# One block's V rows gathered by slot and summed on VectorE, in a streaming encoder step

## The diff under test

Block 7's V tiles are gathered by slot: a tile holds one slot of the block's 128 tokens, a token on each partition. VectorE adds each tile times its weight (one number per partition) to one of two sums in PSUM, even slots in one, odd in the other; the even sum begins with x1, and each of these instructions waits for the one before it. At the end the odd sum is copied to SBUF and added to the even one. The other blocks are as they were.

```diff
+BY_SLOT = 7
+        weight_s = cache_kT
+        slot_acc = [ps[:, i:i + 2, :].rearrange("p a n -> p (a n)") for i in (B_ACC, 2)]
...
-                        gather(order["v", n], v_table, v_idx[:, i, t:t + 1], landed, EXPERTS - 1)
+                        c = k if b == BY_SLOT else t
+                        gather(order["v", n], v_table, v_idx[:, i, c:c + 1], landed, EXPERTS - 1)
...
+                elif kind == "v" and b == BY_SLOT and k % QUAD == QUAD - 1:
+                    slots_summed(b, k // QUAD)
+
+            def slots_summed(v, q):
+
+                rows_of_v = await_quad(dve, quads_before(v) + q)
+                if q == 0:
+                    dve.wait_ge(x1_in, 16 * (v + 1))
+                for i, row in enumerate(rows_of_v):
+                    k = QUAD * q + i
+                    acc = slot_acc[k % 2]
+                    ch.settle()
+                    if k == 1:
+                        ch.put(v_.tensor_scalar(acc, row, weight_s[:, k:k + 1], None, ALU.mult))
+                    else:
+                        ch.put(v_.scalar_tensor_tensor(out=acc, in0=row, scalar=weight_s[:, k:k + 1],
+                                                       in1=acc if k else x1_v[:], op0=ALU.mult, op1=ALU.add),
+                               summed if i == QUAD - 1 and q < v_quads(v) - 1 else None)
+                if q == v_quads(v) - 1:
+                    ch.settle()
+                    ch.put(v_.tensor_copy(x1_v[:], slot_acc[1]))
+                    ch.settle()
+                    ch.put(v_.tensor_tensor(slot_acc[0], slot_acc[0], x1_v[:], ALU.add), summed)
...
+                if u == BY_SLOT:
+                    ch.settle()
+                    ch.put(v_.tensor_copy(weight_s[:], weight[:]))
                 dve.wait_ge(weightT_ready, u + 1)
+                if u == BY_SLOT:
+                    ch.settle()
+                    ch.put(v_.tensor_scalar(weight[:], weight[:], 0.0, float(EXPERTS), ALU.is_equal, ALU.mult))
+                    ch.settle()
+                    ch.put(v_.tensor_tensor(v_idx[:, i, :], u_idx[:, u % UBUF, :], weight[:], ALU.add), v_chosen)
+                    return
...
-                if kind == "v" and k % QUAD == QUAD - 1:
+                if kind == "v" and k % QUAD == QUAD - 1 and b != BY_SLOT:
                     quad(b, k // QUAD)
...
+                if q == 0 and v == BY_SLOT + 1:
+                    pe.wait_ge(summed, quads_before(v))
```

More of the change, by code:

```diff
@@ L787, in spread_out @@
                     act.wait_ge(cleared, 3)
+                if v >= BY_SLOT:
+                    ch.settle()
                 at = n % 2 * PIECE * 32
```

## The program it belongs to

```python
u = u_table[expert]                                   # expert: (tokens, 8 heads, 16)
hid = gelu(einsum('thkd,td->thk', u, xblk))
v = v_table[expert]
return einsum('thk,thkd->td', g * hid, v)             # added to x, then a last RMS norm
```

## Baseline

| | |
|---|---|
| median of 3 runs | 3202.22 us (3202.18 to 3204.33) |
| the profiled execution | 3198.99 us, span 3197.0 us |
| busy: PE, DVE, ACT, POOL | 1865.6, 1907.1, 349.5, 2157.5 us |
| U dots on DVE (L1096) | x1088, 1219 ns each |
| V products on PE (L1488) | x4352, 876 ns each |
| gathers on POOL (L715) | U x1088, 958 ns; V x1072, 1020 ns |

### Profiler output for the unedited kernel

How to read it: one execution, slowest core, us unless ns; L and a number is a source line. 1 busy time by engine, 2 the same in 40 slices (tenths; PEclk the granted TensorE clock), 3 DMA queues, 4 the chain that set the end, 5 groups by cost and what they waited for, 6 DMA issues and landing times. The chain is left out here.

```text
span 3197.0 us, 25249 instructions
## 1 busy us (share of the span) xinstructions
PE 1865.6 (58%) x7901; PEld 723.5 (23%) x7901; DVE 1907.1 (60%) x4622; ACT 349.5 (11%) x788; POOL 2157.5 (67%) x2190
## 2 busy tenths in 40 slices
PE   8976966855953377577634486569544333334537
PEld 4444412333320023233200123222100000000001
DVE  1499694589478845865576645765667544553120
ACT  2221111021100011201100101110000000000000
POOL 0156467666667776776677776776677777777766
PEclk9986977966976688778866698779766556556669
DMA  7699988999999899999989999999889999999887
GB/s 255 225 396 335 404 284 289 400 402 370 397 352 319 307 394 400 367 359 403 369 309 320 310 402 396 361 377 403 320 300 320 328 350 347 349 347 326 288 278 235
DMA packets 384902, 1094.69 MB, mean 342 GB/s; under 512 B 85528, under 2 KB 91296, under 8 KB 384768
## 3 DMA queue, kind: packets, MB, share of 16 engines
q0 software_dynamic: 314032, 952.56, 81.9%
q1 hardware_dynamic: 68272, 131.60, 11.3%
q10 hardware_dynamic: 2464, 8.91, 0.7%
HBM read 1273.98 MB, written 9.44 MB: 401 GB/s over the span
## 5 line engine op out<-in xcount | busy, mean ns | idle before, releaser
L1096 DVE CUSTOM_DVE_ANT_0 ring<-ring,ps 128x1024 f32<-128x1024 f32 x1088 | 1305.3, 1219 | 964.4 <-DMA ring<-in_peer_u_dram,u_idx 947.4
L1488 PE MATMUL ps<-ring,spread 128*32 128x512 f32 x4352 | 830.7, 876 | 1097.4 <-DMA ring<-in_peer_v_dram,v_idx 1093.6
L715 POOL DMA_INDIRECT ring<-in_peer_u_dram,u_idx x1088 | 1042.8, 958 | 507.7 <-issue 266.4
L715 POOL DMA_INDIRECT ring<-in_peer_v_dram,v_idx x1072 | 1093.1, 1020 | 410.4 <-issue 298.5
L1541 PE MATMUL ps<-wbuf,actT 128*128 128x512 f32 (+2 forms) x1536 | 667.9, 590 | 5.4 <-issue 2.7
L1488 PEld LDWEIGHTS ps<-ring,spread 128*32 128x32 f32 x4352 | 157.1, 140 | 1693.3 <-DMA ring<-in_peer_v_dram,v_idx 1031.5
L1541 PEld LDWEIGHTS ps<-wbuf,actT 128*128 128x128 f32 (+1 forms) x1536 | 280.5, 188 | 394.8 <-issue 390.2
L792 ACT COPY spread<-weightT 128x16 f32<-128x16 f32 x64 | 14.3, 223 | 892.5 <-PE ps L1488 855.4
L1155 DVE MAX8 work<-work 128x8 f32<-128x128 f32 (+3 forms) x432 | 80.2, 255 | 45.4 <-ACT work L1010 42.8
L1159 DVE FIND_INDEX8 work<-work 128x8 uint32<-128x128 f32 (+3 forms) x432 | 104.2, 262 | 0.0
L1096 DVE DVE_READ_ACCUMULATOR2_ANT hidden<- 128x1 f32 x1088 | 89.8, 83 | 0.0
(11 more groups left out here) (199 smaller groups left out, 1187.2 us busy)
## 6 DMA issues: line engine op xcount, KB each, us to landing
wbuf<-in_w_in_dram SPq DMA_DIRECT2D x55, 1024.0 KB, 11.7
wbuf<-in_peer_w_q_dram SPq DMA_DIRECT2D x40, 1024.0 KB, 11.7
wbuf<-in_w_out_dram SPq DMA_DIRECT2D x20, 1024.0 KB, 11.9
ring<-in_peer_u_dram,u_idx POOLq DMA_INDIRECT x1088, 6.6
ring<-in_peer_v_dram,v_idx POOLq DMA_INDIRECT x1072
x_v<-x_scratch ACTq DMA_DIRECT2D x8, 512.0 KB, 6.9
out_dram<-x_v ACTq DMA_DIRECT2D x8, 512.0 KB
x_in<-in_x_prompt_dram SPq DMA_DIRECT2D x7, 512.0 KB, 15.6
```

The costliest lines, as they stand in the source:

```text
L715: pool.indirect_dma_start(ring[:, at % RING, :], None, table, bass.IndirectOffsetOnAxis(ap=idx, axis=0), bounds_check=bound, oob_is_err=bo ...
L1096: ch.put(v_.tensor_tensor_reduce(out=row, in0=row, in1=ux_ps, scale=1.0, scalar=0.0, op0=ALU.mult, op1=ALU.add, accum_out=hidden[:, k:k + ...
L1488: mm = pe.matmul(ps[j:j + 32, B_ACC + c, :], spread[:, at:at + 32], tile[:, 512 * c:512 * c + 512], start=(t % 32 == 0), stop=(t % 32 == 3 ...
```

## Expected

It took VectorE to bound the stretch after x1's arrival at 2892.3: 229 us without a pause, to about 3121, where the last dot had ended at 3097. With the tail unchanged, the sum was 24 us: 3226 us, range 3214 to 3240.

## Timing with the edit

New time over old: 1.0047, so close to no change.

The new kernel takes 3216.12 us (median of 8 runs, 3211.14 to 3222.17) against 3201.59 us of the kernel before (8 runs, 3197.08 to 3204.33): ratio 1.0047, 95% interval 1.0036 to 1.0058, so it is some 15 us slower. Its profiled execution took 3212.53 us, with a span of 3210.7 us, 13.7 us longer than the one before.

What follows compares the result with a forecast made beforehand.

Steps and rivals of the forecast that it cites:

- the main mechanism: Block 7: VectorE stands for x1, the ring stops GpSimd, and VectorE's 1.32 us a tile can't regain it; 24 us lost.
- VectorE would stand until about 2892.3 and GpSimd for some 9 us: Block 7's first quad: x1 loads only after block 6's y is stored; the 15-tile ring holds about 19 us of issuing.
- the lost time isn't won back: After x1's arrival: VectorE's 1.32 us a tile is above GpSimd's 1.29, so the stall stays lost.
- taking block 7's products from TensorE would gain next to nothing: From 2870 to 3100 us: TensorE's products are off the path, GpSimd's issuing of gathers sets the pace; bytes gathered stay the same.
- VectorE's load after x1's arrival: From 2892.3: 128 V tiles, 169 us, 45 dots, 58 us, closing copy and addition, 2.4 us; 229 us, to about 3121.
- The queue in front of the last dots: End of block 7: added work runs in order with block 8's dots, whose end releases its V gathers; no size of its own.
- The tail: Behind the last dot: block 8's V rows at GpSimd's pace stay as they were.

## Review

### Why the prediction was right, and where its sum was off

The forecast was 3226 us, in a range of 3214 to 3240, with slower at 92%; measured were 3216 us, against 3202 before. So the way and the main mechanism were right, and the number lies 2 us inside the lower end of the range: a loss of 24 us was forecast, and 15 us were measured. The misses did not cancel, they all went one way. In the table the times count from the start of block 6's final instruction, in each kernel's profile.

| | last U gather of block 8 | first V gather of block 8 | end of the span |
|---|---|---|---|
| before | 212.6 | 223.8 | 320.3 |
| new kernel | 219.9 | 237.3 | 333.6 |
| x1 added only at the close of block 7's sum | 212.2 | 227.9 | 324.1 |
| block 7's last quad (four tiles) and the close done after block 8's weights | 221.9 | 232.7 | 333.1 |
| both of these edits | 213.1 | 224.1 | 324.5 |
| the new kernel with VectorE's sums on half the columns | 219.5 | 231.2 | 327.3 |

**The main cause is the early need of x1.** VectorE starts block 7's sum with x1, which can't be loaded before block 6's y has left the same buffer: VectorE stood 12.73 us, the 15 tiles of the ring filled, and GpSimd stopped for 7.34 us. With x1 added at the close instead, and all else as in the change, the kernel took 3.5 us more than before (0.6 to 6.4) and not 15, and GpSimd had no stop: most of the loss goes with that wait.

**The forecast that VectorE would stand until about 2892.3 and GpSimd for some 9 us was right:** x1 was there at 2891.15, and the stop was 7.34 us, set off by the ring's 15 tiles as reckoned.

**That the lost time isn't won back was right, but the reason given holds for the smaller part of it.** The forecast laid it to VectorE, at 1.32 us a tile above GpSimd's 1.29 us. With VectorE's tiles cut to 0.76 us the time lost in the stop was still not won back (last U gather at 219.5, with full tiles 219.9), and that kernel took 6.4 us more than before. Block 8's first V gather was 7.4 us later than before there, and 13.5 us with full tiles. So the larger part is GpSimd's, which has no spare: it had none before the change either, 1.29 us a gather with nearly all idle time "issue", and a stop of GpSimd counts in full. VectorE's load makes the other 6.1 us.

**The forecast that taking block 7's products from TensorE would gain next to nothing was right.** With both waits removed (x1 added at the close, and the last quad and the close done after block 8's weights), block 8's first V gather went out 224.1 us after block 6's final began, before 223.8. By then VectorE had done 124 of the block's 128 tiles and TensorE none, and the stage up to there was as long as before, not shorter and not longer.

**The term that was mis-sized is VectorE's load after x1's arrival.** The forecast took 229 us: 128 tiles at 1.32, 45 dots at 1.28 and 2.4 for the close. From 2891.15 to the last dot's end at 3111.0 it was 219.9 us, without a pause as forecast. Counted from each start to the next, the dots took 52.0 us and not 58. There were 44 of them, and a dot behind a dot starts after 1.14 us (the eight last ones: (3109.79 - 3101.81) / 7); in the kernel before, where each waits for its row to land, it is some 1.27. The tiles took 165.5 us and not 169: a quad takes 5.17 us, 1.29 us a tile, since what follows a tile starts 1.32 us after it inside a quad and 1.20 us after its last. The close took 2.4 us as forecast. With these two sums the last dot would have been forecast for about 3112 in place of 3121, and the kernel for about 3217.

**The queue in front of the last dots was in that sum, but not named.** The 13.9 us by which block 8's V rows began late were 7.8 us of late gathers and 6.1 us in which the last dots stood behind block 7's last tiles and the close. In the kernel with x1 at the close 4.1 us of that remain, and they make up its loss. Doing the last quad and the close after block 8's weights took the queue away and brought a stop of 4.29 us at the ring in its place, since the quad held four tiles that block 8's gathers needed.

**The tail was as forecast:** 96.3 us from block 8's first V gather to the end, before 96.5.

### What to carry to other kernels

When work moves to another engine, look first at what the new engine needs at its first instruction and not only at what it does per tile: an operand that came half way through before may now be the first wait, and a ring of buffers passes that wait on to the engine that fills it. A stop of the engine that sets the pace was not regained here by making the other engine faster; the load on that other engine, VectorE, cost only its queue in front of the next hand-over, 4 to 6 us. A cure that keeps ring tiles for longer can bring the stop back at another place; count the tiles that it holds.

### What the runs showed of the hardware that was not expected

Two instructions of nearly equal recorded length have different paces on VectorE: the dot lasts 1.22 us in its records and starts every 1.14 us when dots follow each other, while the scaled addition, where it waits for the one before, lasts 1.29 us and starts every 1.32 ((5.26 - 1.29) / 3). The Trainium skill, VectorE: DVE Perf Modes, says in its section "The DRAIN you can't avoid" that a next instruction that isn't held starts before the one ahead of it is done; the dots' 1.14 us against 1.22 agree.

What the wait costs can be read too. The program has every scaled addition wait for the instruction before it, but where a quad follows another quad directly, the wait ahead of its first tile holds nothing: it is on the count of finished quads, which TensorE's quads of the earlier blocks had long brought past the value asked for. That tile starts 1.20 us after the one ahead of it (eight tiles in a row from 3088.94 us took 10.43 us: six steps of 1.32, one of 1.20 and the last one's 1.29), so a wait that holds costs some 0.12 us. No run took the other waits away.

The closing addition of two fp32 operands, one of them in PSUM, took 1232 ns for 1024 columns, the scaled addition 1289. The Trainium skill, VectorE: DVE Perf Modes, section "The TRN2 errata", gives (N + 151) / 0.96 ns for an fp32 addition, an estimate of 1224 ns for N = 1024. The closing addition agrees within 1%, the scaled one is 5% above it. On 512 columns the scaled addition took 756 ns.

TensorE had no matmul for 240 us, up to 3112 us, and its granted clock fell from 0.57 in the 70 us up to 2870 to 0.50. The windows of the new kernel from 2880 us on (the stretch and its length, busy time and count of PE, PEld, DVE, ACT, POOL, then the granted clock, DMA share and GB/s):

```profile
2880.00:2960.00 80.00, 0.00 (x0) 0.00 (x0) 67.41 (x75) 0.66 (x3) 55.59 (x58) 0.50 0.87 299
2960.00:3040.00 80.00, 0.00 (x0) 0.00 (x0) 78.35 (x72) 0.66 (x3) 61.11 (x63) 0.50 0.87 286
3040.00:3111.00 71.00, 0.00 (x0) 0.00 (x0) 69.70 (x73) 1.50 (x2) 44.30 (x46) 0.50 0.80 271
3111.00:3135.00 24.00, 10.35 (x37) 2.74 (x39) 2.82 (x11) 4.10 (x10) 15.85 (x16) 0.62 0.73 235
3135.00:3210.00 75.00, 51.88 (x228) 12.51 (x224) 1.58 (x3) 2.29 (x7) 47.50 (x48) 0.99 0.75 236
```

The same stages of the kernel before:

```profile
2960.00:3040.00 80.00, 40.62 (x212) 7.80 (x212) 14.48 (x23) 2.16 (x5) 61.11 (x63) 0.67 0.89 292
...
3097.00:3121.00 24.00, 10.63 (x35) 2.83 (x37) 2.90 (x11) 4.10 (x10) 15.86 (x16) 0.60 0.73 234
3121.00:3197.00 76.00, 53.53 (x228) 13.24 (x224) 1.57 (x3) 2.29 (x7) 47.50 (x48) 0.96 0.74 233
```

0.50 is the lower of the two levels, 1.2 of 2.4 GHz, for as long as TensorE stood. No cost of it shows: in both kernels block 8's products start at a clock of about 0.6 and go on at 0.96 to 0.99, and GpSimd issues 48 gathers in the last 75 us in both. VectorE's load of 67 to 78 us in 80 did not slow GpSimd's gathers either: 991 ns for a V gather in both kernels.
